# A mixture-of-experts block on one core: the gather yields transposed tokens, and a block's steps come in another order

## The chip, the cores and the metric

The kernel runs on one core of one Trainium2 chip. The metric is the time on the device, in microseconds, from the start to the end of one execution; less is better.

## What is computed

One layer of a hybrid backbone over 256 latent tokens of width 1024, with 256 context tokens: adaLN modulation, neighbourhood attention, and a mixture of experts in which each token goes to 4 of 32 experts. Nearly all of the weights, 403 MB of fp32, are those of the experts:

```python
for e in range(N_EXPERTS):
    hid = xt @ w_up[e] + b_up[e]
    x_glu = jnp.minimum(hid[:, :D_EXPERT], SWIGLU_LIMIT)
    x_lin = jnp.clip(hid[:, D_EXPERT:], -SWIGLU_LIMIT, SWIGLU_LIMIT)
    act = x_glu * jax.nn.sigmoid(SWIGLU_ALPHA * x_glu) * (x_lin + 1)
    y = act @ w_down[e] + b_down[e]
    out = out + gates[:, e:e + 1] * y.astype(jnp.float32)
```

## The kernel before

The engines have a program each and wait for one another by semaphores; the order of the work of an engine is the order in the code. After attention and router, the tokens of each expert are cut into blocks of 64 slots. Every expert has at least one block and those with more than 64 tokens have two or more; with this input there are 35 blocks for 32 experts. Tables that the kernel makes on the chip say which expert owns a block (`whose_i`), how many blocks end with an expert (`ends_i`), and for each token its slot in a block (`rank_col`) and its gate (`gate_col`). PE, VectorE and ScalarE then run a loop over the blocks, `block_step`, once for block 0 and in a hardware loop for the rest.

The weights of an expert come in six chunks of 2 MB, four of up and two of down, into a ring in SBUF that holds exactly six such chunks. SyncE issues chunk j of the next expert when `ring_free` says that the last block of the expert before has used chunk j.

A block on PE, in the order of before:

- up: eight k slices (two to a chunk), each 2 halves (gated, linear) by 2 column groups of 512; `xT` is the stationary side, 64 slots wide, and the two column groups go to partitions 0 to 63 and 64 to 127 of `bank[0]` (gated) and `bank[1]` (linear), so that they run side by side. A product of fp32 is two instructions. Then the biases of both halves, from three bf16 parts, with `bsel` as the stationary side; `up_done`;
- `combine(0, b)`: the first half of the tokens of the block before, from its output `y` and its gates `combT`, into `bank[6]` and `bank[7]`, which VectorE adds to the accumulator (`add_part`). In block 0 `start_sums`, the down bias weighted by the gates, stands there;
- the transposes of `comb` (slots and gates) into `bank[4]`, which ScalarE copies to `combT`;
- `gather(b + 1)`: the next block's 64 tokens, `pick` as the stationary side and `h2` moving, into `bank[3]`; ScalarE copies them to `xe` (`take_xe`);
- `combine(1, b)`;
- the transposes of `act`, two into `bank[5]` (copied to `aT` by VectorE) and two into `bank[4]` (by ScalarE);
- `transpose_xe(b + 1)`: four transposes of the gathered tokens, every second column of `xe` at a time, which ScalarE copies to `xT` (`take_xT`);
- down: eight k slices of two column groups into `bank[2]`, which ScalarE copies to `y`.

VectorE and ScalarE make `act` in between: clamp of the gated half, clamp of the linear half, their product (VectorE), the sigmoid of the gated half (ScalarE), the first `add_part`, and the product with the sigmoid (VectorE). VectorE also makes `pick`, `comb` and `bsel` of the next block.

Ahead of the loop, `gather(0)`, `take_xe(0)`, `transpose_xe(0)` and `take_xT(0)` do the same for block 0, between the steps that make the tables.

Below, "the tail" of a block is what PE does between the last bias product of up and the first product of down.

## Time and profile before

| what | value |
|---|---|
| median of 3 runs | 1312.49 us (1309.84 to 1315.05) |
| time of the profiled execution | 1309.69 us |
| its span, first to last instruction | 1307.9 us |
| PE busy | 1219.1 us (93%) |
| VectorE, ScalarE busy | 381.8 us (29%), 191.6 us (15%) |
| read from HBM over the span | 454 MB, 348 GB/s on the mean |

The profiled execution took 1.8 us more than its span. PE's busy time counts the modelled ends of pipelined products, so 93% does not say that PE is at its peak. The mean rate of the transfers hides stretches at a steady rate and stretches without any.

### The profile page before, as it was taken

How to read it: one execution, taken by the hardware profiler on the slowest of the kernel's cores; microseconds unless marked ns; L12 is line 12 of the kernel's file. 1: busy time of each engine (PE TensorE's matmuls, PEld its weight loads, DVE VectorE, ACT ScalarE, POOL GpSimd, SP SyncE). 2: the span in 40 equal slices, each digit the busy share in tenths (PEclk: the TensorE clock that was granted, in tenths of full speed). 3: DMA queues.
4: the chain of work that ended last, by engine and by line, in shares of the span. 5: the costliest groups of instructions: out<-in, count | busy, mean ns of one | idle time of the engine just before them, and what ended most of it. 6: DMA issues, size and time to landing. Idle time of an engine off the chain costs nothing.

```text
span 1307.9 us, 15366 instructions
## 1 busy us (share of the span) xinstructions
PE 1219.1 (93%) x5850; PEld 540.0 (41%) x5851; DVE 381.8 (29%) x785; ACT 191.6 (15%) x376; POOL 62.1 (5%) x87
## 2 busy tenths in 40 slices
PE   2899999979999999999999999999999999999996
PEld 1788735554343344333333333333344343333332
DVE  1854345643111321111222111111221112221114
ACT  2100146311100111000111010000111001101101
POOL 2230025100000000000000000000000000000000
PEclk9899999979999999999999999999999999999998
DMA  9974387435499999999999999999599999999690
GB/s 379 350 169 169 125 290 192 163 129 206 179 381 430 427 430 427 429 428 428 428 428 429 428 430 427 429 428 428 236 416 429 428 427 429 428 429 429 268 384 33
DMA packets 54757, 455.46 MB, mean 348 GB/s; under 512 B 22496, under 2 KB 22520, under 8 KB 26032
## 3 DMA queue, kind: packets, MB, share of 16 engines
q1 hardware_dynamic: 52128, 449.86, 84.3%
q10 hardware_dynamic: 2176, 3.75, 0.9%
q0 software_dynamic: 432, 1.57, 0.3%
q8 instruction: 13, 0.21, 0.1%
q14 instruction: 8, 0.07, 0.0%
HBM read 454.11 MB, written 1.05 MB: 348 GB/s over the span
## 4 chain that ended last, share of the span: by engine, by line
PE 55%; DMA 35%; DVE 4%; issue 2%; ACTq 2%; ACT 1%; POOL 0%; DVEq 0%; SPq 0%; POOLq 0%
DMA ring<-in_moe_w_up 35%; PE bank L1181 23%; PE bank L1228 9%; PE bank L998 8%; PE bank L1013 2%; PE bank L1071 2%; PE bank L956 2%; PE bank L1167 2%; PE bank L1021 1%; PE bank L1034 1%; ACTq L450 1%; DVE hT_mem L887 1%; DVE v_mem L893 1%; DVE v_mem L894 1%; PE bank L1115 1%
## 5 line engine op out<-in xcount | busy, mean ns | idle before, releaser
L1181 PE MATMUL bank<-ring,v_mem 128*64 128x512 f32 x2240 | 495.6, 594 | 28.7 <-DMA ring<-in_moe_w_up 28.3
L1181 PEld LDWEIGHTS bank<-ring,v_mem 128*64 128x64 f32 x2240 | 181.2, 137 | 334.7 <-issue 274.5
L1228 PE MATMUL bank<-ring,v_mem 128*64 128x512 f32 x1120 | 248.1, 594 | 1.5
L893 DVE TENSOR_SCALAR v_mem<-bank 128x512 f32<-128x512 f32 x35 | 24.2, 692 | 718.7 <-PE bank L1191 718.7
L1228 PEld LDWEIGHTS bank<-ring,v_mem 128*64 128x64 f32 x1120 | 92.6, 137 | 132.7 <-issue 132.5
L569 ACT ACTIVATE v_mem<-v_mem 128x512 f32<-128x512 f32 x35 | 22.1, 630 | 537.8 <-DVE v_mem L893 537.8
L887 DVE TENSOR_TENSOR hT_mem<-hT_mem,bank 128x512 f32<-128x512 f32 x140 | 89.4, 680 | 8.0 <-PE bank L1167 8.0
L1167 PE MATMUL bank<-v_mem 64*128 64x512 f32 x280 | 78.8, 640 | 3.4 <-ACT v_mem L581 0.8
L1107 PE MATMUL bank<-q_mem,pT_mem 128*64 128x512 f32 x288 | 71.4, 617 | 1.3 <-DVE pT_mem L836 1.3
L368 POOL TENSOR_TENSOR rstd<-ms,neghalf 128x1 f32<-128x1 f32 (+1 forms) x8 | 4.8, 594 | 1077.0 <-DVE ms L617 1077.0
L581 ACT ACTIVATE v_mem<-bank 128x512 f32<-128x512 f32 x35 | 20.9, 597 | 228.6 <-PE bank L1228 228.6
L998 PE MATMUL bank<-mod_high,ring_low 128*128 128x256 f32 (+1 forms) x128 | 44.8, 350 | 6.0 <-DVE ring_low L681 5.9
L1167 PEld LDWEIGHTS bank<-v_mem 64*128 64x128 f32 x280 | 21.2, 184 | 48.7 <-DVE hT_mem L887 32.6
L1013 PE MATMUL bank<-kT_mem,q_mem 64*128 64x512 f32 x64 | 34.8, 641 | 0.9 <-DVE v_mem L692 0.9
L554 ACT ACTIVATE hT_mem<-bank 128x512 f32<-128x512 f32 x36 | 21.5, 597 | 77.6 <-PE bank L1107 77.6
L1107 PEld LDWEIGHTS bank<-q_mem,pT_mem 128*64 128x64 f32 x288 | 17.8, 138 | 28.6 <-issue 27.1
L998 PEld LDWEIGHTS bank<-mod_high,ring_low 128*128 128x128 f32 x128 | 25.4, 199 | 9.8 <-DVE ring_low L681 7.3
L1071 PE MATMUL bank<-ring,hT_mem 128*128 128x512 f32 x64 | 27.7, 594 | 0.0
L897 DVE SCALAR_TENSOR_TENSOR v_mem<-v_mem 128x512 f32<-128x512 f32 x35 | 24.2, 692 | 3.7
L906 DVE COPY v_mem<-bank 128x256 f32<-128x256 f32 x35 | 14.9, 425 | 35.0 <-PE bank L1213 35.0
L998 PE MATMUL bank<-ring_low,mod_high 128*128 128x512 f32 x64 | 24.9, 389 | 0.0
L426 POOL TENSOR_SCALAR mod<-mod,rinv 128x512 f32<-128x512 f32 x32 | 22.3, 696 | 38.2 <-DVE rinv L739 38.0
(215 smaller groups left out, 969.5 us busy)
## 6 DMA issues: line engine op xcount, KB each, us to landing
ring<-in_moe_w_up SPq DMA_DIRECT2D x128, 2048.0 KB, 23.2
ring<-in_moe_w_down SPq DMA_DIRECT2D x64, 2048.0 KB, 20.3
ring<-in_ada_w SPq DMA_DIRECT2D x24, 1024.0 KB, 9.4
ring<-in_na_w_qkv SPq DMA_DIRECT2D x12, 1024.0 KB, 23.6
tokens<-in_na_rpb SPq DMA_DIRECT2D x64, 64.0 KB, 6.3
ring<-in_na_w_o SPq DMA_DIRECT2D x4, 1024.0 KB, 17.6
gain<-in_norm_g POOLq DMA_DIRECT2D x3, 512.0 KB, 5.8
tokens<-in_x ACTq DMA_DIRECT2D x1, 1024.0 KB, 12.2
```

Of the source, the lines that this page charges most:

```text
L426: g.tensor_scalar(probs[u % 4], probs[u % 4], rinv[:, u % 4:u % 4 + 1], 1.0, ALU.mult, ALU.mult).then_inc(prob_ready, 1)
L887: d.tensor_tensor(dst, dst, bank[banks[n]][:, :], ALU.add).then_inc(acc_done, 1)
L893: d.tensor_scalar(glu, bank[0][:, :], LIMIT, None, ALU.min).then_inc(glu_ready, 1)
L897: d.scalar_tensor_tensor(act, lin, 1.0, glu, ALU.add, ALU.mult).then_inc(pre_ready, 1)
L956: last = mm(bank[b][32 * j:32 * j + 32, :], condT[:, k, :], wchunk(n)[:, HALF * j:HALF * j + HALF], start=k == 0, stop=k == KC - 1)
L998: last = mm(out_, left, right, start=k == 0 and part == 0, stop=k == KC - 1 and part == 2)
L1013: mm(bank[u % 3][:, :], qT[p0:p0 + HD, h // 2, P * t:P * t + P], kT[p0:p0 + HD, h // 2, :], start=True, stop=True).then_inc(s_done, 1)
L1071: last = mm(bank[4 + 2 * t + i][:, :], oT[:, k, P * t:P * t + P], wpair(WO, k)[:, HALF * i:HALF * i + HALF], start=k == 0, stop=k == KC - 1)
L1107: last = mm(bank[3][64 * n:64 * n + 64, :], pick[:, t, :], h2[:, t, HALF * n:HALF * n + HALF], start=t == 0, stop=t == 1)
L1167: mm(bank[banks[n]][:, :], combT[64 * n:64 * n + 64, t, :], y[64 * n:64 * n + 64, :], start=True, stop=True).then_inc(part_done, 1)
L1181: last = mm(bank[half][64 * n:64 * n + 64, :], xT[:, k % 4, 64 * (k // 4):64 * (k // 4) + 64], w[:, c0:c0 + HALF], start=k == 0, stop=False)
L1228: last = mm(bank[2][64 * n:64 * n + 64, :], aT[:, j, 64 * half:64 * half + 64], w[:, HALF * n:HALF * n + HALF], start=k == 0, stop=k == KC ...
```

## The change

The gather swaps its sides: `h2` is stationary, 128 of every second column at a time, and `pick` moves, so that the product is the transposed block, [128 features, 64 slots] for each k slice, and one copy by ScalarE makes `xT` of it. `xe`, its copy and the four transposes go. Up runs its first six k slices as before; of the last chunk it finishes the gated half with its bias (`glu_done`), then the linear half (`up_done`). VectorE clamps the gated half, and multiplies it by the sigmoid, before it clamps the linear half; the first `add_part` comes behind `act`. On PE the gather follows `combine(0, b)`, then the transposes of `act`, then `combine(1, b)`, then the transposes of `comb`, now into `bank[1]`; the wait for `combT` stands at the head of up. ScalarE takes `xT` first, then the upper half of `aT`, then `combT`.

The diff, without the lists of semaphores and the view `xe`:

```diff
@@ -82,7 +82,7 @@
         v_mem = sb("v_mem", [P, 4 * D])
         v = v_mem[:, :].rearrange("p (t d) -> p t d", t=4)
 
-        xT = v_mem[:, 0:512].rearrange("p (j s) -> p j s", j=4)
+        xT = v_mem[:, 0:512].rearrange("p (k s) -> p k s", k=KC)
         glu = v_mem[:, 512:1024]
         lin = v_mem[:, 1024:1536]
         sig = v_mem[:, 1536:2048]
...
@@ -548,39 +546,29 @@
                     take_exp_gate(0)
             take_exp_gate(1)
 
-            def take_xe(b):
-
+            def take_xT(b):
                 sc.wait_ge(gather_done, b + 1)
-                s.activation(xe, bank[3][:, :], ACT.Copy).then_inc(xe_ready, 1)
-
-            def take_xT(b):
-                sc.wait_ge(xeT_done, b + 1)
-                s.activation(xT, bank[3][:, :].rearrange("p (j s) -> p j s", j=4), ACT.Copy).then_inc(xT_ready, 1)
-
-            take_xe(0)
+                s.activation(xT, bank[3][:, :].rearrange("p (k s) -> p k s", k=KC), ACT.Copy).then_inc(xT_ready, 1)
+
             sc.wait_ge(gT_done, 1)
             s.activation(gT, bank[7][0:E, 0:TOK], ACT.Copy).then_inc(gT_ready, 1)
             take_xT(0)
             sc.wait_ge(rT_done, 1)
             s.activation(rT, bank[7][0:E, 0:TOK], ACT.Copy).then_inc(rT_ready, 1)
 
-            def block_step(b, is_first=False):
+            def block_step(b):
                 sc.wait_ge(glu_ready, b + 1)
                 s.activation(sig, glu, ACT.Sigmoid, scale=ALPHA).then_inc(sig_ready, 1)
-                take_xe(b + 1)
-
-                sc.wait_ge(combT_done, b + 1)
-                if not is_first:
-                    sc.wait_ge(part_done, b * 4 + 4)
-                s.activation(combT, bank[4][:, 0:TOK].rearrange("p (t s) -> p t s", t=2), ACT.Copy).then_inc(combT_ready, 1)
+                take_xT(b + 1)
                 sc.wait_ge(aT_high, b + 1)
                 s.activation(aT[:, 2:4, :], bank[4][:, 0:TOK].rearrange("p (j s) -> p j s", j=2),
                              ACT.Copy).then_inc(aT_act, 1)
-                take_xT(b + 1)
+                sc.wait_ge(combT_done, b + 1)
+                s.activation(combT, bank[1][:, 0:TOK].rearrange("p (t s) -> p t s", t=2), ACT.Copy).then_inc(combT_ready, 1)
                 sc.wait_ge(ring_free, b * PER + (EXP + PER))
                 s.activation(y, bank[2][:, :], ACT.Copy).then_inc(y_ready, 1)
 
-            block_step(0, is_first=True)
+            block_step(0)
             last_block = number_of_blocks(sc)
             with sc.Fori(1, last_block) as b:
                 block_step(b)
...
@@ -889,19 +877,20 @@
             def block_step(b, is_first=False):
                 ve.wait_ge(gather_done, b + 1)
                 make_pick(rank_col, b + 1)
+                ve.wait_ge(glu_done, b + 1)
+                d.tensor_scalar(glu, bank[0][:, :], LIMIT, None, ALU.min).then_inc(glu_ready, 1)
+                ve.wait_ge(glu_ready, b + 1)
+                ve.wait_ge(sig_ready, b + 1)
+                d.tensor_tensor(glu, glu, sig, ALU.mult).then_inc(pre_ready, 1)
                 ve.wait_ge(up_done, b + 1)
-                d.tensor_scalar(glu, bank[0][:, :], LIMIT, None, ALU.min).then_inc(glu_ready, 1)
                 d.tensor_scalar(lin, bank[1][:, :], LIMIT, -LIMIT, ALU.min, ALU.max).then_inc(lin_ready, 1)
-                ve.wait_ge(glu_ready, b + 1)
+                ve.wait_ge(pre_ready, b + 1)
                 ve.wait_ge(lin_ready, b + 1)
-                d.scalar_tensor_tensor(act, lin, 1.0, glu, ALU.add, ALU.mult).then_inc(pre_ready, 1)
+                d.scalar_tensor_tensor(act, lin, 1.0, glu, ALU.add, ALU.mult).then_inc(act_ready, 1)
+                make_bsel(b + 1)
                 if not is_first:
                     ve.wait_ge(acc_done, b * 4)
                 add_part(0, b, is_first)
-                ve.wait_ge(pre_ready, b + 1)
-                ve.wait_ge(sig_ready, b + 1)
-                d.tensor_tensor(act, act, sig, ALU.mult).then_inc(act_ready, 1)
-                make_bsel(b + 1)
                 ve.wait_ge(aT_low, b + 1)
                 d.tensor_copy(aT[:, 0:2, :], bank[5][:, 0:TOK].rearrange("p (j s) -> p j s", j=2)).then_inc(aT_dve, 1)
                 add_part(1, b, is_first)
...
@@ -1100,20 +1089,13 @@
             mm(bank[6][:, 2 * E:3 * E], ones[:, :], mask[:, 1, :], start=False, stop=True).then_inc(rank_done, 1)
             def gather(b):
 
-
                 pe.wait_ge(pick_ready, b + 1)
-                for t in range(2):
-                    for n in range(2):
-                        last = mm(bank[3][64 * n:64 * n + 64, :], pick[:, t, :], h2[:, t, HALF * n:HALF * n + HALF],
+                for k in range(KC):
+                    c0 = 2 * P * (k // 2) + k % 2
+                    for t in range(2):
+                        last = mm(bank[3][:, SLOTS * k:SLOTS * k + SLOTS], h2[:, t, c0:c0 + 2 * P - 1:2], pick[:, t, :],
                                   start=t == 0, stop=t == 1)
                 last.then_inc(gather_done, 1)
-
-            def transpose_xe(b):
-                pe.wait_ge(xe_ready, b + 1)
-                for j in range(4):
-                    c0 = 2 * P * (j // 2) + j % 2
-                    last = tr(bank[3][:, P * j:P * j + P], xe[:, c0:c0 + 2 * P - 1:2], ident[:, :])
-                last.then_inc(xeT_done, 1)
 
             gather(0)
 
...
@@ -1124,7 +1106,6 @@
             for t in range(2):
                 last = tr(bank[7][0:E, P * t:P * t + P], gate_e2[:, t, :], ident[:, :])
             last.then_inc(gT_done, 1)
-            transpose_xe(0)
             pe.wait_ge(rank_ready, 2)
             pe.wait_ge(gT_ready, 1)
             for t in range(2):
...
@@ -1169,54 +1150,65 @@
 
             def block_step(b, e, is_first=False):
 
+                def up(half, k):
+
+                    w = expert_chunk(k // 2)[:, 2 * D * (k % 2):2 * D * (k % 2) + 2 * D]
+                    for n in range(2):
+                        c0 = D * half + HALF * n
+                        last = mm(bank[half][64 * n:64 * n + 64, :], xT[:, k, :], w[:, c0:c0 + HALF],
+                                  start=k == 0, stop=False)
+                    return last
+
+                def add_bias(half):
+
+                    for n in range(2):
+                        c0 = D * half + HALF * n
+                        last = mm(bank[half][64 * n:64 * n + 64, :], bsel, bup_parts[:, c0:c0 + HALF],
+                                  start=False, stop=True)
+                    return last
 
                 pe.wait_ge(xT_ready, b + 1)
-                for k in range(KC):
+                if not is_first:
+                    pe.wait_ge(combT_ready, b)
+                for k in range(KC - 2):
                     if k % 2 == 0:
                         expert_chunk_here(pe, e, k // 2)
-                    w = expert_chunk(k // 2)[:, 2 * D * (k % 2):2 * D * (k % 2) + 2 * D]
-                    for half in range(2):
-                        for n in range(2):
-                            c0 = D * half + HALF * n
-                            last = mm(bank[half][64 * n:64 * n + 64, :], xT[:, k % 4, 64 * (k // 4):64 * (k // 4) + 64],
-                                      w[:, c0:c0 + HALF], start=k == 0, stop=False)
+                    up(0, k)
+                    last = up(1, k)
                     if k % 2 == 1:
                         last.then_inc(ring_free, 1)
                     if is_first and k == 3:
                         make_tables()
+                expert_chunk_here(pe, e, UPS - 1)
                 pe.wait_ge(bsel_ready, b + 1)
-                for half in range(2):
-                    for n in range(2):
-                        c0 = D * half + HALF * n
-                        last = mm(bank[half][64 * n:64 * n + 64, :], bsel, bup_parts[:, c0:c0 + HALF],
-                                  start=False, stop=True)
-                last.then_inc(up_done, 1)
+                up(0, KC - 2)
+                up(0, KC - 1)
+                add_bias(0).then_inc(glu_done, 1)
+                up(1, KC - 2)
+                up(1, KC - 1).then_inc(ring_free, 1)
+                add_bias(1).then_inc(up_done, 1)
 
                 if is_first:
                     start_sums(0)
                 else:
                     pe.wait_ge(y_ready, b)
-                    pe.wait_ge(combT_ready, b)
                     combine(0, b)
-                pe.wait_ge(comb_ready, b + 1)
-                for t in range(2):
-                    last = tr(bank[4][:, P * t:P * t + P], comb[:, t, :, :].rearrange("p a s -> p (a s)"), ident[:, :])
-                last.then_inc(combT_done, 1)
                 gather(b + 1)
+                pe.wait_ge(act_ready, b + 1)
+                for j in range(2):
+                    last = tr(bank[5][:, P * j:P * j + P], act[:, j:HALF:4], ident[:, :])
+                last.then_inc(aT_low, 1)
+                for j in range(2):
+                    last = tr(bank[4][:, P * j:P * j + P], act[:, 2 + j:HALF:4], ident[:, :])
+                last.then_inc(aT_high, 1)
                 if is_first:
                     start_sums(1)
                 else:
                     combine(1, b)
-
-                pe.wait_ge(act_ready, b + 1)
-                for j in range(2):
-                    last = tr(bank[5][:, P * j:P * j + P], act[:, j:HALF:4], ident[:, :])
-                last.then_inc(aT_low, 1)
-                pe.wait_ge(combT_ready, b + 1)
-                for j in range(2):
-                    last = tr(bank[4][:, P * j:P * j + P], act[:, 2 + j:HALF:4], ident[:, :])
-                last.then_inc(aT_high, 1)
-                transpose_xe(b + 1)
+                pe.wait_ge(comb_ready, b + 1)
+                for t in range(2):
+                    last = tr(bank[1][:, P * t:P * t + P], comb[:, t, :, :].rearrange("p a s -> p (a s)"), ident[:, :])
+                last.then_inc(combT_done, 1)
                 pe.wait_ge(aT_dve, b + 1)
                 pe.wait_ge(aT_act, b + 1)
                 for k in range(KC):
```

## Rows read from the trace of the kernel before

**Rows 1.** The page: span; groups (line, engine, shapes, count, busy, mean ns).

```profile
span 1307.9 us, 15366 instructions
...
L893 DVE TENSOR_SCALAR v_mem<-bank 128x512 f32<-128x512 f32 x35 | 24.2, 692 | 718.7 <-PE bank L1191 718.7
...
L554 ACT ACTIVATE hT_mem<-bank 128x512 f32<-128x512 f32 x36 | 21.5, 597 | 77.6 <-PE bank L1107 77.6
```

**Rows 2.** Chain that ended last, in time: start us, us, what.

```profile
384.14 13.73 PE bank L1181 x64
...
411.43 13.73 PE bank L1181 x64
...
825.17 3.68 PE bank L1181 x16
...
854.54 3.68 PE bank L1181 x16
```

**Rows 3.** Windows of the expert loop: busy us by engine, PEclk, DMA share, GB/s.

```profile
345.00:360.00 15.00, 14.81 (x70) 6.09 (x70) 5.10 (x13) 2.67 (x6) 0.00 (x0) 1.00 0.00 0
...
540.00:900.00 360.00, 338.00 (x1550) 125.55 (x1550) 78.47 (x175) 39.65 (x75) 0.00 (x0) 1.00 1.01 428
...
925.00:930.00 5.00, 5.00 (x26) 2.05 (x24) 0.00 (x0) 0.00 (x0) 0.00 (x0) 1.00 0.00 0
...
955.00:960.00 5.00, 5.00 (x26) 2.07 (x24) 0.00 (x0) 0.60 (x1) 0.00 (x0) 1.00 0.91 334
```

**Rows 4.** Timeline of PE, tail of one block: start us, busy us, instructions.

```profile
425.53 1.13 PE L1167 MATMUL bank<-v_mem 64*128 64x512 f32 x4
426.59 0.44 PE L1203 MATMUL bank<-ident,pT_mem 128*128 128x128 f32 x2
426.95 1.94 PE L1107 MATMUL bank<-q_mem,pT_mem 128*64 128x512 f32 x8
428.97 1.13 PE L1167 MATMUL bank<-v_mem 64*128 64x512 f32 x4
430.03 0.51 PE L1213 MATMUL bank<-ident,v_mem 128*128 128x128 f32 x2
...
430.95 0.64 PE L1115 MATMUL bank<-ident,hT_mem 128*128 128x128 f32 x4
431.63 1.94 PE L1228 MATMUL bank<-ring,v_mem 128*64 128x512 f32 x8
```

**Rows 5.** Weight loads by line and shape: count, busy us, mean ns.

```profile
L1181 PEld LDWEIGHTS bank<-ring,v_mem 128*64 128x64 f32 x2240 | 181.2, 137 | 334.7 <-issue 274.5 <-DMA ring<-in_moe_w_up 60.1
...
L1115 PEld LDWEIGHTS bank<-ident,hT_mem 128*128 128x128 f32 x144 | 20.4, 208 | 0.4 <-ACT hT_mem L554 0.4
...
L1071 PEld LDWEIGHTS bank<-ring,hT_mem 128*128 128x128 f32 x64 | 12.1, 190 | 15.6 <-issue 14.8 <-DVE hT_mem L744 0.8
...
L1203 PEld LDWEIGHTS bank<-ident,pT_mem 128*128 128x128 f32 x70 | 7.0, 140 | 26.5 <-issue 26.5
```

**Rows 6.** Timeline of PE before and at the start of the expert loop.

```profile
278.32 3.60 PE L1091 MATMUL bank<-wr,kT_mem 128*128 128x32 f32 x16 [4.66 <-ACT kT_mem L544]
...
293.14 3.61 PE L1107 MATMUL bank<-q_mem,pT_mem 128*64 128x512 f32 x8 [1.34 <-DVE pT_mem L836]
...
298.92 7.09 PE L1181 MATMUL bank<-ring,v_mem 128*64 128x512 f32 x32 [0.37 <-issue]
```

**Rows 7.** Timeline of PE, tail of block 0.

```profile
315.14 1.98 PE L1159 MATMUL bank<-tokens,pT_mem 32*128 32x512 f32 x4
...
322.47 7.09 PE L1228 MATMUL bank<-ring,v_mem 128*64 128x512 f32 x32
```

**Rows 8.** Windows before the expert loop, columns as in rows 3.

```profile
278.30:282.00 3.70, 3.68 (x18) 3.70 (x19) 1.28 (x1) 0.36 (x1) 0.28 (x1) 0.50 0.72 306
...
296.00:296.50 0.50, 0.50 (x2) 0.00 (x0) 0.00 (x0) 0.00 (x0) 0.00 (x0) 0.50 0.00 0
296.50:297.00 0.50, 0.50 (x7) 0.31 (x6) 0.00 (x1) 0.20 (x1) 0.00 (x0) 0.96 0.00 0
```

More of the change, by code:

```diff
@@ L143, in build @@
         bup = tokens[0:E, 0:2, :].rearrange("p a d -> p (a d)")
-        xe = hT_mem[:, 0:HALF]
         bup_parts = tokens[:, 2, :].bitcast(BF16)[0:3 * E, :]
@@ L194, in build @@
         tables_ready, rank_ready, bsel_ready, bup_split = sem("tables_ready"), sem("rank_ready"), sem("bsel_ready"), sem("bup_split")
-        xe_ready, xeT_done = sem("xe_ready"), sem("xeT_done")
         pick_ready, comb_ready = sem("pick_ready"), sem("comb_ready")
         gather_done, xT_ready, combT_done, combT_ready = sem("gather_done"), sem("xT_ready"), sem("combT_done"), sem("combT_ready")
-        up_done, glu_ready, lin_ready = sem("up_done"), sem("glu_ready"), sem("lin_ready")
+        glu_done, up_done, glu_ready, lin_ready = sem("glu_done"), sem("up_done"), sem("glu_ready"), sem("lin_ready")
         sig_ready, pre_ready, act_ready = sem("sig_ready"), sem("pre_ready"), sem("act_ready")
```

## The prediction

> **What bounds the kernel now.** I read the page first, for the span, 1307.9 us [rows 1]; the profiled execution's own time is 1.8 us more, 1309.69, and the sums below are made against that. The chain in order of time comes next, because the expert loop alternates between two limits, and the reader should see them there [rows 2]. In one stretch a block's 64 up instructions start every 27.29 us (384.14 to 411.43) and every piece of the chain is TensorE: TensorE sets the pace. In another the last up chunk arrives every 29.37 us (825.17 to 854.54): the transfers of one expert, 12.6 MB, set it. Counting those rows, 18 of the 35 blocks are paced by transfers, 14 up to 913 us and 4 up to 1222. There TensorE has 29.37 - 27.29 = 2.08 us a block to spare, and work added inside that is free.
>
> The windows by stage then say what a slower or faster TensorE block is worth [rows 3]. From 540 to 900 us the transfers run at 428 GB/s without a gap: the order of the PE work means nothing there. But they stand still three times: at 345 to 360, around 925 to 930, and near the end, after the chain's last transfer-paced block at 1222. The ring holds one expert, and 35 blocks serve 32 experts: where one has more than 64 tokens, and so two blocks, the next expert's first chunk is loaded only when the second block has used its slot. At these places one TensorE block is on the path, from the last up chunk of the first block, through its tail (between up and down) and its down product, to the first two up slices of the second. The restart has a second gap, in 955 to 960 us (334 GB/s): the first down slot comes free only after the second block's tail.
>
> So a tail longer by d costs: block 0 and block 1 before the first restart, block 2's tail at its second gap; two tails at the second stop; and at the third all the last three blocks, behind which only the output lies. That is block 0 plus seven times d. The rest is hidden while d stays under 2.08.
>
> **The tail, part by part.** [rows 4] show PE in the tail of a TensorE-paced block. Start to start: first combine 1.06, two comb transposes 0.36, gather with the wait behind it 2.02, second combine 1.06, four act transposes in two pairs with their waits 0.92, four token transposes with the drain 0.68: 6.10 us from 425.53 to 431.63.
>
> Removed: the token transposes, ScalarE's copy of the gathered tokens ahead of them, and the waits for act and for the accumulator in the 2.02 and 0.92.
>
> Changed: the gather. Before, it is 4 products, 8 instructions, with 64 weight columns and 512 moving columns, two at a time in two column halves. After, it is 16 products (8 k by 2 t), 32 instructions of 128x64, each with its own load of 128 weight columns. What does such a load cost? At the full clock (1.00, 2.4 GHz) a 64-column load takes 137 ns and a 128-column one 190 [rows 5]; 64 columns more cost 53, so 128 occupy 106 ns. The router product gives the same: 16 instructions of 128x32 take 3.60 us at the lower clock [rows 6], 225 ns each at half the clock, and the 32 moving columns do not show. Two products of 512 moving columns side by side take 2 x 13.73/64 = 0.43 us in the up loop [rows 2]; 64 columns are an eighth of that, 54 ns, and hide under a load of 106 as well. So 32 x 0.106 = 3.4 us is the least.
>
> The new weights are also every second column of h2. In the transposes a contiguous 128-column load takes 140 ns, one with a step 208: 68 more [rows 5]. If the step limits how fast elements are fetched, a load takes the larger of 106 and the spacing of stepped loads: 20.4 us for 36 sets of four are 567 ns a set, (567 - 208)/3 = 120 ns; if it adds to each load, 106 + 68 = 174. I take 120, since the stepped transposes are the nearest rows and already include a fetch of 128 elements: 32 x 0.12 = 3.84 us, with 3.4 and 5.6 as ends.
>
> The Trainium skill ("SBUF — State Buffer", section on the two sides of SBUF) holds that fp32 reads step for free while two of them fall in one 16-byte line, as they do with this step of 8 bytes; by it the gather would take 3.4 us and the total below would be 9.0 instead of 12.5. The trace disagrees: the loads at line 1115 step by 8 bytes and take 208 ns against 140.
>
> Moved: the act transposes go behind the gather, comb's behind the second combine. New tail: combine 1.06 + gather 3.84 + four act transposes 0.48 (0.12 each) + drain 0.20 (0.68 - 0.48) + combine 1.06 + comb transposes 0.36 = 7.00. d = +0.90 us (0.46 to 2.63).
>
> The gated half first: the same 32 up products and 4 bias products run in another order, nothing, or at most a drain, 0.2 us, for one more change between fp32 and bf16. VectorE's clamp, ScalarE's sigmoid and the product move ahead of the end of up; what remains after it is two VectorE operations of 0.69 [rows 1], 1.4 us, where before there were four and an accumulation. PE needs act only after combine and gather, 4.9 us later, so this saves nothing beyond the waits already removed; were the gather 2 us as before, it would still be covered. ScalarE's take of xT (0.60, as line 554 [rows 1]) now waits for the gather, and its copy of the upper act half, of half that size, is queued behind it: both end some 1.2 us after the gather (an estimate), while PE has transposes, combine and comb transposes for 2.1. The wait for combT moved to the head of up is covered by the down product, 7 us. Queues of transfers are not touched.
>
> Block 0 has two bias sums (1.98) in the place of the combines (1.13) [rows 4, 7], 0.85 more each: 8.70 against 7.33 (315.14 to 322.47), +1.37.
>
> **The start.** The first gather runs at half clock. The granted clock was 0.50 (1.2 GHz) through the router products and the ranks, and rose to 0.96 only at 296.5 us, at the end of the dense gather that began at 293.14 [rows 6, 8]. The new first gather is made of loads like the router's, and 16 of those, from 278.3 on, did not raise it. So 32 x 0.225 = 7.2 us in place of 3.61. Behind it 2.17 us passed before (copy, transposes, copy, to 298.92); now one copy, behind the gates' transposes and copy, an estimated 1.7. Up starts 3.1 us later. If up then starts at 0.50 and stays there as the old gather did, for 3.4 us, it loses half of that, 1.7. Together 4.8 us. If the clock rises at 296.5 anyway, 15 loads are done by then, 17 more take 2.0, and the start costs 1.4.
>
> **Sum.** 4.8 + 1.37 + 7 x 0.90 = 12.5 us. After the second stop TensorE is behind the transfers and regains only 2.08 - 0.90 a block, so it stays behind to the end; by its own path 14 tails cost 12.6 less the 8.3 that it waited in four blocks, 4.3, just less than the five tails (4.5) counted from there. 1309.69 + 12.5 = 1322.2. The median of the runs lies 2.8 above the profiled one: 1325.0 us.
>
> **The rivals.**
> *Cheap loads, faster.* If weight loads of this gather came at the rate of the contiguous transposes' (50 ns less than the 190 of line 1071, so 56), the gather would take 1.8 us, some 1.9 with its moving side, and d would be -1.04; the start saves 1.5, block 0 0.6: 1.5 + 0.6 + 7.3 = 9.4, 1303 us. Decided at 92 ns a load (2.94 us). Against it stand 190 ns at line 1071 and 225 at the router: 0.06.
> *Nearly nothing.* 106 ns a load and a clock that rises on time: 1.4 + 0.93 + 7 x 0.46 = 5.6, 1318 us, under the 0.5% (6.6 us) that a measurement here can tell from no change. Each half is possible: 0.16.
> *TensorE paces everything.* If the step adds to the load (174 ns), or the clock falls in each tail during the gather, d passes 2.08 and no block waits for a transfer: 34 tails of 2.63, less the 18 x 2.08 = 37 of spare time, + 3.1 + 4.8 = 60, 1373 us. For it: the 68 ns are real, and the clock was 0.50 under router loads. Against: the fetch of 120 ns explains them too, and the granted clock is 1.00 in all the rows of the expert loop [rows 3]: 0.13.
> *The forecast*, 120 ns a load, the start at 1.4 to 4.8: 9 to 15 us, 0.65.
>
> **How the numbers follow.** 1325 is the likeliest. The range leaves out the faster case and TensorE pacing everything, and runs from the nearly-nothing case to a d of 1.5 (about 22 us): 1314 to 1336. Slower by over 0.5%: forecast and pacing, 0.78. Same: 0.16. Faster: 0.06.
>
> **What the profile will show.** Right: a gather of 32 instructions in 3.4 to 4 us at clock 1.00; TensorE's period in the stretch before 500 us near 28.2; transfers still every 29.37 us from about 750; the transfers' restart after the first stop 7 us later (4.8 + 1.37 + 0.90); act ready long before PE takes it; up starting near 302 us, with a clock below 1.00 there. The prediction is wrong if a load takes under 92 or over 155 ns, or if PE waits in the tail for act, xT or combT.

## The result, and the profile after

The kernel with the change took 1332.09 us in the median of 4 runs (1330.92 to 1334.92), the kernel before 1313.77 on the same chip (1309.84 to 1316.23): a ratio of 1.0143, 95% interval 1.0117 to 1.0169, or 18.3 us more where 12.5 were forecast. The profiled execution took 1334.92 us, 25.23 more than that of before. Of these, 7.3 lie ahead of the changed code and 17.9 behind its start.

**The gather and the tail of a block** came out as the sum had them. Timeline of PE in a TensorE-paced block after (start us, us, engine, line, instructions), to set against [rows 4]:

```profile
448.67 1.13 PE L1148 MATMUL bank<-v_mem 64*128 64x512 f32 x4
449.73 3.98 PE L1096 MATMUL bank<-pT_mem,q_mem 128*128 128x64 f32 x32
453.55 0.44 PE L1199 MATMUL bank<-ident,v_mem 128*128 128x128 f32 x2
453.82 0.41 PE L1202 MATMUL bank<-ident,v_mem 128*128 128x128 f32 x2
454.16 1.13 PE L1148 MATMUL bank<-v_mem 64*128 64x512 f32 x4
455.22 0.44 PE L1210 MATMUL bank<-ident,pT_mem 128*128 128x128 f32 x2
455.58 7.09 PE L1220 MATMUL bank<-ring,v_mem 128*64 128x512 f32 x32
```

Start to start the gather takes 3.82 us, 119 ns for each of its 32 loads (120 assumed), and the tail 6.91 (7.00; before 6.10). No line carries an idle time in brackets: PE waits for nothing in it. VectorE finishes act in this block at 449.69 + 0.69 = 450.4, and PE takes it at 453.55. The chain of the two paces, after (start us, us, what), beside [rows 2]:

```profile
434.57 12.02 PE bank L1158 x56
...
462.67 12.02 PE bank L1158 x56
...
846.55 1.94 PE bank L1158 x8
...
875.92 1.94 PE bank L1158 x8
```

TensorE's period is 28.10 us (before 27.29), and where transfers pace, from 645 us to 935, the last chunk still comes every 29.37.

**The start and block 0** cost more. Timeline of PE after, columns as above, to set against [rows 6, 7]:

```profile
300.43 7.09 PE L1096 MATMUL bank<-pT_mem,q_mem 128*128 128x64 f32 x32 [1.34 <-DVE pT_mem L824]
...
309.62 9.47 PE L1158 MATMUL bank<-ring,v_mem 128*64 128x512 f32 x32
...
328.23 1.98 PE L1140 MATMUL bank<-tokens,pT_mem 32*128 32x512 f32 x4
330.13 5.99 PE L1096 MATMUL bank<-pT_mem,q_mem 128*128 128x64 f32 x32
...
336.90 3.78 PE L1140 MATMUL bank<-tokens,pT_mem 32*128 32x512 f32 x4
...
341.23 9.03 PE L1220 MATMUL bank<-ring,v_mem 128*64 128x512 f32 x32
```

And the windows of these stretches (busy us of PE, PEld, DVE, ACT, POOL; then the granted clock, DMA share, GB/s):

```profile
309.60:314.00 4.40, 4.40 (x14) 1.29 (x15) 1.66 (x9) 1.59 (x2) 0.00 (x0) 0.50 0.00 0
314.50:315.00 0.50, 0.50 (x4) 0.14 (x2) 0.00 (x0) 0.00 (x0) 0.00 (x0) 1.00 0.00 0
...
331.00:331.50 0.50, 0.50 (x7) 0.50 (x6) 0.50 (x1) 0.00 (x0) 0.00 (x0) 1.00 1.07 459
331.50:332.00 0.50, 0.50 (x5) 0.50 (x5) 0.03 (x1) 0.00 (x0) 0.00 (x0) 0.52 0.99 426
...
346.00:348.00 2.00, 2.00 (x12) 0.62 (x10) 0.00 (x0) 0.00 (x0) 0.00 (x0) 1.00 0.13 33
```

The reader is to see two low stretches. The first was forecast: the gather at 300.43 takes 7.09 us, and up starts at 0.50 (1.2 GHz), so that its first 32 instructions take 9.47 instead of 7.09. The second was not: in block 0's tail the clock fell to 0.50 between 331.5 and 332, some 1.4 us into the gather, with PE busy throughout, and it was back at 1.00 in the window from 346. The gather took 5.99 us, the second bias sum 3.78 against 1.98 for the same four instructions just before, the down product 9.03 against 7.09.

**Where the 25.2 us arise**, by starts of the same work in both traces:

- up to the first gather: 300.43 - 293.14 = +7.3. Here the code is the same. The attention stage runs at 0.50 from about 171 to 188 us, at 1.00 in the trace of before (windows of 175 to 180 us, after and before):

```profile
175.00:180.00 5.00, 5.00 (x23) 2.84 (x23) 1.19 (x3) 2.30 (x6) 1.38 (x2) 0.50 1.02 410
```

```profile
175.00:180.00 5.00, 5.00 (x39) 2.81 (x39) 3.05 (x8) 3.19 (x8) 1.52 (x3) 1.00 1.02 415
```

- first gather to the start of up: 9.19 - 5.78 = +3.4 (forecast 3.1)
- up of block 0: +2.4 (1.7)
- tail of block 0: 13.00 - 7.33 = +5.7, and its down product: 9.03 - 7.09 = +1.9 (together 1.37)
- block 1's tail: +0.8, and from the first restart of the transfers to the end +3.7 (together, seven tails, 6.3)

The restarts show it on the DMA queue (start us, us, the up chunks of the next expert; after, then before):

```profile
381.98 10.85 SPq L318 DMA_DIRECT2D ring<-in_moe_w_up  x4
...
956.29 10.85 SPq L318 DMA_DIRECT2D ring<-in_moe_w_up  x4
...
1266.26 10.85 SPq L318 DMA_DIRECT2D ring<-in_moe_w_up  x4
```

```profile
360.45 10.63 SPq L320 DMA_DIRECT2D ring<-in_moe_w_up  x4
...
934.08 10.63 SPq L320 DMA_DIRECT2D ring<-in_moe_w_up  x4
...
1242.66 10.63 SPq L320 DMA_DIRECT2D ring<-in_moe_w_up  x4
```

They are 21.5, 22.2 and 23.6 us late: all but 3.7 of the 25.2 is lost before the first restart.

### The profile page after: what moved, and what is told of

It is laid out like the page before. It is cut to its first block, busy times and chain, and to the rows that moved or that the text cites. A ratio compares the mean times of both kernels' runs of the same rounds, so it can differ in the third digit from the quotient of the medians.

```text
span 1333.2 us, 16805 instructions
## 1 busy us (share of the span) xinstructions
PE 1269.6 (95%) x6570; PEld 611.6 (46%) x6571; DVE 385.7 (29%) x785; ACT 166.9 (13%) x340; POOL 64.4 (5%) x87
## 4 chain that ended last, share of the span: by engine, by line
PE 75%; DMA 21%; ACTq 1%; DVE 1%; issue 1%; ACT 0%; POOL 0%; SPq 0%; POOLq 0%; DVEq 0%
PE bank L1158 28%; DMA ring<-in_moe_w_up 21%; PE bank L1220 13%; PE bank L987 9%; PE bank L1096 8%; PE bank L1148 4%; PE bank L1002 3%; PE bank L1060 2%; PE bank L945 2%; PE bank L1010 2%; PE bank L1023 1%; ACTq L448 1%; PE bank L1166 1%; PE bank L1210 1%; PE bank L1080 1%
## 5 line engine op out<-in xcount | busy, mean ns | idle before, releaser
L1158 PEld LDWEIGHTS bank<-ring,v_mem 128*64 128x64 f32 x2240 | 160.7, 137 | 327.8 <-issue 298.4
L1096 PEld LDWEIGHTS bank<-pT_mem,q_mem 128*128 128x128 f32 x1152 | 143.5, 203 | 28.0 <-issue 26.5
L1096 PE MATMUL bank<-pT_mem,q_mem 128*128 128x64 f32 x1152 | 148.5, 290 | 1.3 <-DVE pT_mem L824 1.3
L1220 PEld LDWEIGHTS bank<-ring,v_mem 128*64 128x64 f32 x1120 | 78.2, 138 | 147.1 <-issue 147.1
L569 ACT ACTIVATE v_mem<-bank 128x512 f32<-128x512 f32 x35 | 20.9, 597 | 234.5 <-PE bank L1220 234.5
L551 ACT ACTIVATE v_mem<-bank 128x512 f32<-128x512 f32 x36 | 21.5, 596 | 197.2 <-PE bank L1096 197.2
L1002 PE MATMUL bank<-kT_mem,q_mem 64*128 64x512 f32 x64 | 38.9, 707 | 0.9 <-DVE v_mem L680 0.9
L884 DVE TENSOR_TENSOR v_mem<-v_mem 128x512 f32<-128x512 f32 x35 | 24.2, 692 | 26.8 <-ACT v_mem L561 26.8
L1010 PEld LDWEIGHTS bank<-ident,mod 128*128 128x128 f32 x128 | 14.7, 151 | 27.6 <-issue 16.9
L1166 PE MATMUL bank<-tokens,mod 96*64 96x512 bf16 x140 | 27.2, 381 | 0.0
## 6 DMA issues: line engine op xcount, KB each, us to landing
ring<-in_na_w_o SPq DMA_DIRECT2D x4, 1024.0 KB, 18.3
tokens<-in_x ACTq DMA_DIRECT2D x1, 1024.0 KB, 12.5
```

The lines of the kernel that those rows point to most:

```text
L1002: mm(bank[u % 3][:, :], qT[p0:p0 + HD, h // 2, P * t:P * t + P], kT[p0:p0 + HD, h // 2, :], start=True, stop=True).then_inc(s_done, 1)
L1010: last = tr(bank[3 + u % 2][:, P * kc:P * kc + P], probs[u % 4][:, P * kc:P * kc + P], ident[:, :])
L1096: last = mm(bank[3][:, SLOTS * k:SLOTS * k + SLOTS], h2[:, t, c0:c0 + 2 * P - 1:2], pick[:, t, :], start=t == 0, stop=t == 1)
L1158: last = mm(bank[half][64 * n:64 * n + 64, :], xT[:, k, :], w[:, c0:c0 + HALF], start=k == 0, stop=False)
L1166: last = mm(bank[half][64 * n:64 * n + 64, :], bsel, bup_parts[:, c0:c0 + HALF], start=False, stop=True)
L1220: last = mm(bank[2][64 * n:64 * n + 64, :], aT[:, j, 64 * half:64 * half + 64], w[:, HALF * n:HALF * n + HALF], start=k == 0, stop=k == KC ...
```

## The experiments

The theory after the result: the longer gather is the loss, 0.8 us in each tail that counts and the rest where its loads meet a low clock; the other order of the tail is a gain that pays part of it back. Rivals: the order itself costs; the step of the gather's columns is the cost; the clock falls because the first gather keeps it low. Each ratio is against the kernel before on the same chip.

**The order alone.** The change's order, with the gather, copy and transposes of before put back. In this kernel the slices of xT also stand in another order than up reads them: up's products take other operands, of the same shapes, and the output is not the layer's.

```
 def gather(b):
     for t in range(2):
         for n in range(2):
             mm(bank[3][64*n:64*n+64, :], pick[:, t, :], h2[:, t, HALF*n:HALF*n+HALF], ...)
...
     tr(bank[1][...], comb...)      # combT
+    transpose_xe(b + 1)
```

> The order of after (gated half first, act transposes behind the gather, comb transposes last) with the gather of before (pick stationary, then copy and four transposes, now put behind the comb transposes). Theory, the gather is the whole loss: the tail between up and down falls from 6.10 us (before) to about 5.6, since the gather is 1.71 us again and no wait for act or the accumulator is left; up starts as in before, near 299 us plus what the stage ahead brings; the clock stays at 1.00 in block 0; the whole is some 3 to 5 us below before, ratio about 0.997. Rival, the order itself costs: the tail is 6.1 us or longer, PE waits in it for act, xT or combT, and the ratio is 1.00 or more.

1308.67 us (1304.77 to 1309.95), ratio 0.9955 (0.9943 to 0.9967). Its tail in a TensorE-paced block (timeline of PE):

```profile
451.06 1.13 PE L1165 MATMUL bank<-v_mem 64*128 64x512 f32 x4
452.12 1.94 PE L1105 MATMUL bank<-q_mem,pT_mem 128*64 128x512 f32 x8
453.99 0.51 PE L1216 MATMUL bank<-ident,v_mem 128*128 128x128 f32 x2
...
456.57 1.94 PE L1238 MATMUL bank<-ring,v_mem 128*64 128x512 f32 x8
```

The tail is 5.51 us against 6.10, without a wait: the order is a gain, of 0.4%. With xT in the order that up reads, the output is the layer's and the time the same:

```
-  s.activation(xT, bank[3][:, :].rearrange("p (j s) -> p j s", j=4), ACT.Copy)
+  s.activation(xT.rearrange("p (h j) s -> p j h s", h=2), bank[3][:, :].rearrange("p (j h s) -> p j h s", j=4, h=2), ACT.Copy)
```

> The order of after with the gather of before, as the run before it, but with xT written in the order in which up reads it (ScalarE's copy takes its source in another order, the same 512 elements). Theory: as that run, a tail of 5.5 us and a ratio of 0.995 to 0.997. Rival: a copy out of order is slow enough to be waited for ahead of up; then the tail or the head of up shows a wait on ScalarE.

1308.23 us in 12 runs (1304.70 to 1312.01), ratio 0.9963 (0.9945 to 0.9981), tail 5.51. This one is the base of the later experiments on the order.

**The gather alone.** The order of before, with the new gather and without the token transposes and ScalarE's copy ahead of them.

```
-  for t in range(2):
-      for n in range(2):
-          mm(bank[3][64*n:64*n + 64, :], pick[:, t, :], h2[:, t, HALF*n:HALF*n + HALF], ...)
+  for k in range(KC):
+      c0 = 2*P*(k//2) + k%2
+      for t in range(2):
+          mm(bank[3][:, SLOTS*k:SLOTS*k + SLOTS], h2[:, t, c0:c0 + 2*P - 1:2], pick[:, t, :], ...)
...
-  transpose_xe(b + 1)
```

> The order of before with the gather of after. Theory, the gather is the whole loss: the tail becomes 6.10 - 0.68 (token transposes gone) + 3.84 - 1.71 = 7.55 us, TensorE's period about 28.7; up starts some 10 us later or 3.4 later if the stage ahead runs as in before, its first 4 to 5 us at clock 0.50; the whole is 20 to 28 us over before, more than the change. Rival, the order costs: this kernel is less than 10 us over before.

1349.56 us (1345.20 to 1349.59), ratio 1.0269 (1.0254 to 1.0284): 35 us, more than expected. The tail is 7.81 us (444.45 to 452.26) where 7.55 was expected, with a wait of 0.52 ahead of down, and the period 28.99. The restarts lie at 375.97, 955.84 and 1274.76, which is 15.5, 21.8 and 32.1 after those of before. In the first number one tail is 1.7, the rest start and block 0, where the clock fell as in the change (gather 6.12 us, down 8.67). The miss is in the later two. Between the second and third restart lie 318.92 us, 11 periods of 28.99: TensorE, which regains only 29.37 - 28.99 = 0.38 us a block, never catches up with the transfers there. So the spare time of 2.08 us a block hides none of the 1.71 in that stretch.

**The first gather in its old form.** The change, with gather(0) and its copy and transposes as before; all later blocks as in the change.

```
-            gather(0)
+            gather_old(0)
...
+            transpose_xe(0)
```

> After, with the gather of block 0 alone (ahead of the loop) in the form of before; the gather for block 1, in the tail of block 0, is the new one. Theory, the start costs 5.7 us (3.4 of loads at half clock, 2.3 of up at half clock): up starts as in before relative to the gather's start, at clock 1.00, and the kernel is some 6 us below after. The fall of the clock in the tail of block 0 (6.3 us in the profile of after): if the new gather itself brings it on, it is seen here too; if it comes from the late rise of the clock in up, or from chance, it is gone, and the kernel is some 12 us below after.

1321.85 us (1320.54 to 1324.77), ratio 1.0065 (1.0050 to 1.0080): 10 us less than the change, between the 6 and the 12 of the expectation. In the profiled executions it is 14.1: 2.7 of it ahead of the first gather, 5.7 from there to the tail of block 0, 6.3 in that tail and its down product, and 0.6 comes back later. The first gather takes 3.68, up's first instructions 7.09, and block 0 shows no fall of the clock (timeline of PE):

```profile
319.85 1.98 PE L1170 MATMUL bank<-tokens,pT_mem 32*128 32x512 f32 x4
321.76 3.98 PE L1108 MATMUL bank<-pT_mem,q_mem 128*128 128x64 f32 x32
...
326.19 1.98 PE L1170 MATMUL bank<-tokens,pT_mem 32*128 32x512 f32 x4
...
328.47 7.09 PE L1250 MATMUL bank<-ring,v_mem 128*64 128x512 f32 x32
```

The same kernel once more, for whether this repeats:

> The run with the gather of block 0 alone in the form of before, once more. It was the only one of five profiles with the new gather in the tail of block 0 whose clock stayed at 1.00 there. If the early dense gather is what keeps the clock up, it does so again: the gather in that tail takes 3.8 us. If it was chance, the gather may take 5 to 6 us this time, with a half clock behind it.

1323.05 us in the one execution, and block 0's gather is 3.98 again.

**No step in the gather's columns.** VectorE writes h2 sorted by k slice, and the router's weights are loaded to match, so that the gather's loads are contiguous.

```
-  d.scalar_tensor_tensor(h2[:, t, :], h2[:, t, :], rstd..., shift2[:, :], MULT, ADD)
+  for k in range(2):
+      d.scalar_tensor_tensor(kslice(h2[:, t, :], k), kslice(h2[:, t, :], k), rstd..., pair(shift2[:, :], k), MULT, ADD)
...
-  mm(..., h2[:, t, c0:c0 + 2*P - 1:2], pick[:, t, :], ...)
+  mm(..., h2[:, t, P*k:P*k + P], pick[:, t, :], ...)
```

> After, with h2 written by VectorE in the order of the k slices (two instructions in the place of each one, some 0.3 us more ahead of the router), so that each gather load reads 128 columns side by side. Theory, a load costs 106 ns by itself and the step adds 14: the gather takes 3.4 to 3.5 us instead of 3.83, the tail 6.5 instead of 6.9, the kernel 2 to 3 us below after. Rival, the step is the cost: the gather falls to 2 us or less, the tail under 5.2, the kernel at least 8 us below after.

1323.74 us (1321.39 to 1328.04), ratio 1.0083 (1.0056 to 1.0110). Timeline of PE:

```profile
437.82 1.13 PE L1157 MATMUL bank<-v_mem 64*128 64x512 f32 x4
438.88 3.79 PE L1105 MATMUL bank<-pT_mem,q_mem 128*128 128x64 f32 x32
442.50 0.44 PE L1208 MATMUL bank<-ident,v_mem 128*128 128x128 f32 x2
```

The gather takes 3.62 us, 113 ns a load: the step costs 6 ns of 119. It is not the cause. The median is 8 us under that of the change, on another chip, of which 0.2 us a tail would explain some 1.4. The profiles show where the rest lies: this one is 8.9 us shorter, and its first gather starts 10.0 us earlier (290.41 against 300.43), ahead of the loop, for a reason that was not followed. From the first gather on it is no shorter, so that a gain of 1.4 us in the time is not shown.

**Both halves finished together.** The order of the previous base (the old gather, right xT), but up ends as before the change: both halves' products, then both bias products.

```
-  up(0, KC-2); up(0, KC-1); add_bias(0); up(1, KC-2); up(1, KC-1); add_bias(1)
+  for k in range(KC): up(0, k); up(1, k)
+  add_bias(0); add_bias(1)
```

> The run with xT in the right order (order of after, gather of before), with up as before: both halves of every k slice in turn, both biases at the end. Theory, the gated half first is worth little: act is ready some 3.0 us after the first combine starts, PE asks for it after 2.9, so the tail is 5.5 to 5.9 us and the kernel within 3 us of that run. Rival, it is the main gain of the order: PE waits for act, the tail is 6.2 us or more and the kernel is no faster than before.

1317.89 us in 12 runs, ratio 1.0030 (1.0011 to 1.0049). The expectation that the order of the halves is worth little fell. Timeline of PE:

```profile
460.14 1.13 PE L1165 MATMUL bank<-v_mem 64*128 64x512 f32 x4
461.20 1.94 PE L1105 MATMUL bank<-q_mem,pT_mem 128*64 128x512 f32 x8
463.64 0.51 PE L1211 MATMUL bank<-ident,v_mem 128*128 128x128 f32 x2 [0.50 <-DVE v_mem L898]
463.98 0.40 PE L1214 MATMUL bank<-ident,v_mem 128*128 128x128 f32 x2
464.93 1.13 PE L1165 MATMUL bank<-v_mem 64*128 64x512 f32 x4 [0.55 <-DVE hT_mem L884]
...
466.84 1.51 PE L1233 MATMUL bank<-ring,v_mem 128*64 128x512 f32 x6
```

Two waits come back, 0.50 for act and 0.55 for the accumulator that VectorE adds to after act, and the tail is 6.70 instead of 5.51. Finishing the gated half first is worth 1.2 us a tail, but only beside a short gather: here act is there 3.5 us after combine starts, and the change's combine and gather occupy PE for 4.88.

**Work between the output projection and the first gather.** PE stands idle or at the low clock there. Fillers, products of 128x128 by 128x512 whose sums nobody reads, go ahead of the router, the ranks and the gather. First 10, 5 and 3 of them, on the order base and on the change:

```
+  def filler(n):
+      for _ in range(n):
+          mm(bank[3][:, :], ident[:, :], scale2[:, 0:HALF], start=True, stop=True)
```

> The run with xT in the right order, with 18 dense products (128 by 128 by 512, results unused) put where PE waits between the output projection and the first gather: 10 behind the first token half's transposes, 5 ahead of the ranks, 3 behind them. Theory, the clock is what makes that stretch long: it stays at 1.00, the router products take 1.8 us each instead of 3.6, the first gather 1.9 instead of 3.6, up starts 4 to 7 us earlier, and the kernel is 4 to 6 us below the one without fillers. Rival: VectorE's chain sets that stretch, and less than 2 us is won.

1309.19 us, ratio 0.9980 (0.9959 to 1.0002): nothing gained. The clock is 1.00, but a filler takes 0.87 us (10 in 8.75), and PE has more of them than idle time: from the first token transposes to up it is 26.6 us, 26.3 without fillers.

> After, with the same 18 dense products. Theory, the half clock costs after 5.7 us at the start and is what lets the clock fall in block 0: the new first gather takes 3.9 us instead of 7.1, up runs at 1.00 from its first product, no fall in block 0's tail, and with the faster router the kernel is 10 to 17 us below after, some 0 to 6 above before. Rival, the new gather lets the clock fall wherever it follows the bias sums: block 0's gather takes 5.9 us again and the kernel is under 10 below after.

1322.75 us, ratio 1.0081 (1.0051 to 1.0111), some 8 us under the change by the ratios, where 10 to 17 were expected. The first gather takes 3.87 us at the full clock and up starts at 7.09 for 32, yet in block 0 the clock falls again (timeline of PE):

```profile
317.08 1.98 PE L1148 MATMUL bank<-tokens,pT_mem 32*128 32x512 f32 x4
318.99 5.36 PE L1104 MATMUL bank<-pT_mem,q_mem 128*128 128x64 f32 x32
...
325.13 3.78 PE L1148 MATMUL bank<-tokens,pT_mem 32*128 32x512 f32 x4
```

So the fall in block 0 does not need a late rise at the start. Half as many fillers, 5, 2 and 1, on the order base:

> The run with xT in the right order, with 5, 2 and 1 dense products in the places where the earlier filler run had 10, 5 and 3; they took 0.86 us each there and not 0.43, and held PE up. Theory, the clock stays at 1.00 between the output projection and the loop and the fillers end when PE's work is due: up starts 3 to 6 us earlier than in the run without fillers (26.3 us after the first token transposes), ratio 0.992 to 0.995. Rival, VectorE's and ScalarE's chain sets that stretch: under 2 us are won.

1299.79 us (1298.55 to 1306.80), ratio 0.9903 (0.9875 to 0.9932): this beats both kernels. Timeline of PE, with the fillers at L1078:

```profile
272.98 1.04 PE L1087 MATMUL bank<-ident,q_mem 128*128 128x128 f32 x8
273.85 4.46 PE L1078 MATMUL bank<-mod,ident 128*128 128x512 f32 x10
278.67 1.94 PE L1095 MATMUL bank<-wr,kT_mem 128*128 128x32 f32 x16 [0.36 <-ACT kT_mem L544]
...
288.70 1.94 PE L1113 MATMUL bank<-q_mem,pT_mem 128*64 128x512 f32 x8 [0.40 <-DVE pT_mem L833]
...
292.82 1.08 PE L1183 MATMUL bank<-ring,v_mem 128*64 128x512 f32 x4 [0.37 <-issue]
```

The router product takes 1.94 us where it took 3.60 [rows 6], the gather 1.94 instead of 3.61, and up starts 19.8 us after the first token transposes, 6.5 earlier. The same fillers on the change itself:

> After, with 5, 2 and 1 dense products as in the fastest run so far (1299.8 us, order of after with the gather of before). The two differ in the gather alone, and both should have clock 1.00 from the output projection to the loop. Theory, 1.40 us a tail (6.91 against 5.51): the first gather takes 3.8 us, up starts about as early as there (0 to 1 us later), and the kernel is 1.40 for block 0 and five to six times 1.40 behind it, 9 to 11 us over that run, 1309 to 1312, or up to 6 more where the clock falls in block 0's tail, as it did in four of seven profiles. Rival, the gather costs little once the clock is up: less than 5 us over that run.

1322.15 us (1317.64 to 1326.66), ratio 1.0069 (1.0045 to 1.0093): 22 us above the order with these fillers, where 9 to 11 were expected, and up to 6 more with a fall in block 0. In its profile the first gather takes 3.98 us, but the attention stage has a stretch at 0.50 from about 172 to 182 us, and block 0's tail falls again (gather 6.15 us, bias sum 3.78, down 8.84). The two profiles differ by 23.6 us: 5.3 ahead of the first gather, 7.7 in block 0's tail and down (1.4 of it expected), and 10.6 elsewhere, which is 1.4 between the first gather and up and 9.2 behind block 0, or 6.5 tails of 1.40. So the gather has its price with the clock up as well.

**The gather twice.** The change, with the gather issued twice in every block but block 0, so that each block of the loop holds twice the loads; the second set writes the same sums again.

```
+  if not is_first:
+      gather(b + 1, signals=False)
   gather(b + 1)
```

> After, with the gather issued twice in every block but block 0 (the second writes the same values again). Theory, the price of the gather is 3.83 us of PE and nothing hides it: the tail is 6.91 + 3.83 = 10.7 us, TensorE's period 31.9, above the 29.37 of the transfers, so that TensorE paces every block and the kernel is 80 to 95 us over after, with the clock at 1.00 in the loop. Rival: 7.7 us of loads in a row let the clock fall in each block as in block 0; then the period is 34 us or more and the kernel is over 150 us above after.

1439.59 us in the one execution. Timeline of PE:

```profile
354.99 7.75 PE L1096 MATMUL bank<-pT_mem,q_mem 128*128 128x64 f32 x64
362.57 0.44 PE L1202 MATMUL bank<-ident,v_mem 128*128 128x128 f32 x2
```

The 64 instructions take 7.58 us start to start (354.99 to 362.57), 118 ns a load; the period is 31.87 and TensorE paces all blocks: 23 of them longer by 31.87 - 28.10 and the 11 that transfers paced in the change by 31.87 - 29.37 are 114 us. Measured were 107 over the change, 105 between the two profiled executions, more than the 80 to 95 expected. Here the first gather starts 3.6 us earlier than in the change's profile and block 0 is 6.9 shorter, which with the 114 leaves 104. The window of the loop:

```profile
400.00:1400.00 1000.00, 1000.00 (x5576) 498.66 (x5574) 202.10 (x434) 78.42 (x156) 0.00 (x0) 1.00 0.89 369
```

The granted clock stays at 1.00 with 7.6 us of loads in each block. Block 0, where the gather is issued once, shows no fall in this run (3.98 us), although the first gather took 7.09.

## Why the prediction was right, and where it was mis-sized

**The price of a load was right.** 119 ns against 120, from the right row for the wrong reason. The stepped transposes were read as a limit on the fetch of stepped elements; without a step the same loads take 113. So these fp32 products cost 113 ns a load with the columns side by side, near the lower bound of 106, and the step of 8 bytes adds 6. What misled was the time that the trace lists for a load: in the gather it is 203 ns on the mean with the step and 198 without, while the loads follow one another every 119 and 113. It is not the price of a load. The prediction set the Trainium skill ("SBUF — State Buffer", on the two sides of SBUF), which has this step free, against the trace. For the products' loads the measurement is close to that page (6 ns of 113). For the load times of the transposes in [rows 5], 208 against 140, no run took the step out.

**The tail, its order and its waits were right.** 6.91 us against 7.00, period 28.10 against 28.2, transfers at 29.37, act long ready, no wait for xT or combT. That the gated half first saves nothing in the change follows from two runs, not from one of its own: with the halves together act was there 3.5 us after combine starts, and the change asks for it after 4.88. With the gather of before, what removes the waits is this edit and not the new place of the transposes alone, as the prediction had it: 1.2 us a tail.

**The start was right in its mechanism and a little under-sized.** 3.4 + 2.4 = 5.8 us, 1.0 over the upper of its two bounds (1.4 and 4.8): up stayed at 0.50 until about 314.4, for 4.8 us rather than 3.4.

**The seven tails were over-sized**, 4.5 us instead of 6.3. A tail cost 0.81 instead of 0.90, and block 2's was not passed on at the second gap: at 905.28 (846.55 + 2 x 29.37) up's last chunk is 21.4 us behind that of before, 883.91 (825.17 + 2 x 29.37), no more than at the restart (21.5). From there the five tails gave 25.2 - 21.4 = 3.8, near 5 x 0.81.

**The term that failed is block 0**, "8.70 against 7.33, +1.37". It was worked out at the full clock; a fall in the tail stood only in the rival in which TensorE paces everything. Tail and down took 7.6 us more, 6.3 of them not in the sum. With it the sum is 12.5 + 1.0 - 1.8 + 6.3 = 18.0, which is what the profiles leave beside the attention stage (17.9); it has to be, since the corrections are read from the same two profiles. Two signs failed by it and by the attention stage: up was to start near 302 us and started at 309.62 (7.3 of the miss is attention), and the first restart was to come 7 us later and came 21.5 later (7.3 attention, 6.3 block 0, 1.0 the start). The medians differ by 18.3, near 17.9, and that may be chance: which runs hold which fall is not on record. Each run's mean granted clock is: 0.971 to 0.975 in the four runs of the change, and the profiled one, 0.971, would be at 0.982 without its two unforeseen stretches (an estimate: 17 and 13.6 us at half the clock in 1333). So it is likely that every run of the change held at least one of them. That the result lies inside the stated range is luck in this part: the upper end, 1336, was set for a tail of +1.5 us in each block, not for a fall in one.

**What makes the clock fall in block 0's tail stays open.** It fell there in five profiles with the new gather (the change, the gather alone, without the step, both with fillers) and not in three (both with the old first gather, the gather twice); with the old gather there it fell in none of six. Not the late rise at the start decides it: with fillers the clock was up early and fell, with the gather twice it rose late and did not. Nor do the instructions alone: up to the end of block 0 the gather twice issues the same ones as the change, and one fell and the other did not. So far a fall there goes with the new gather, but in the later blocks it never came, at 7.6 us of loads either. Whether the three without it are chance is not settled, and with it whether these 6.3 us are the change's price in every execution.

**The attention stage** falls in code that the change doesn't touch, and in profiles of either gather: in 8 of the 14, among them two with the old gather everywhere (both halves together, 10 fillers on the order), and not in the profile of before. It lies ahead of every edited instruction, and so it is not counted as the change's price. Runs of the kernel before spread from 1309.78 to 1321.30 us on one chip, and their mean granted clock goes along: 0.986 or 0.987 in the nine runs under 1312 us, 0.979 in the longest, though 0.986 again in one of 1313.99. That falls in the attention stage are behind most of this spread is inferred: only a profile says where the clock fell.

## What to carry to other kernels

A product with a narrow moving side cost its weight loads here: the swap of the gather's operands put 32 loads of 119 ns in the place of 8 instructions of 234 (1.87 us in the order alone), 1.95 us more, and saved four transposes of 0.57 us together and a copy off the path, so the transposes were the cheaper way to transposed tokens. Price such a swap by counting loads, and a second time at half the clock in each stage where the trace shows the clock low; and say what a fall would cost where it is at full, since here that was the largest single term (6.3 us). Try the parts of a change one at a time: here the order was worth 0.4%, hidden by an edit that cost 1.8% on top (1.0143 against 0.9963). With a little dense work, sized to the gap, ahead of the first gather, the order was worth 1.0%.

## What the runs showed of the hardware that was not expected

The granted clock fell from 1.00 to 0.50 while PE was busy without a gap: in block 0's tail, 1.4 us into a gather of 128-column fp32 loads with 64 moving columns, for 13.6 us. At the start, 7.1 us of the same loads at 0.50 did not raise it; it rose 4.8 us into the up products behind them. In the steady loop the same gather, even twice in a row, left it at 1.00. The same code does not always do the same: in the attention stage the clock fell in 8 of 14 profiles. And a contiguous fp32 slice is loaded only 6 ns faster than one with a step of 8 bytes in these products (113 and 119), far under the 198 and 203 ns that the trace lists for one load.
